# An eight-core encoder layer: the squares of the first norm are summed by TensorE chunk by chunk, and the first group's products run in another order

**Profile.** The page is one execution under the profiler, slowest core; times in us unless marked ns, Lnnn a source line. Parts: engine busy times, 40 slices in busy tenths (PEclk is TensorE's granted clock), DMA queues, the critical chain, the costliest instruction groups (busy, mean ns, idle before and its releaser), DMA issues.

```text
span 951.8 us, 15953 instructions; the slowest of 8 cores (942.7 to 951.8 us)
## 1 busy us (share of the span) xinstructions
PE 895.8 (94%) x6599; PEld 847.5 (89%) x6599; DVE 612.4 (64%) x764; ACT 445.4 (47%) x658; POOL 300.3 (32%) x193
## 2 busy tenths in 40 slices
PE   2869999999999999999999799999999999989996
PEld 1759999999999999999999799999999987557784
DVE  4998665745666465564675846654484945369983
ACT  5435544345444444444463333433531555478662
POOL 1692564444546355322300000000302510046341
PEclk9879999999999999999999799999999999999998
DMA  9004546485465753324598465555533555559990
GB/s 267 10 1 133 153 148 209 149 244 168 133 224 166 212 167 134 124 77 164 168 255 252 150 199 159 177 191 181 175 123 135 177 177 221 188 209 325 326 322 22
DMA packets 45687, 166.89 MB, mean 175 GB/s; under 512 B 6408, under 2 KB 7984, under 8 KB 33840
## 3 DMA queue, kind: packets, MB, share of 16 engines
q1 hardware_dynamic: 45584, 165.87, 54.6%
q0 software_dynamic: 32, 0.01, 0.0%
HBM read 133.30 MB, written 32.57 MB: 174 GB/s over the span
## 4 chain that ended last, share of the span: by engine, by line
PE 75%; DVE 9%; DMA 6%; ACT 2%; POOL 2%; issue 1%; POOLq 0%; DVEq 0%; ACTq 0%
PE ps L786 23%; PE ps L787 22%; PE ps L788 22%; DVE lo L1928 4%; DMA raw<-in_w_slabs_dram 3%; POOL x_sum L2012 2%; DVE h L1667 2%; DMA d_in<-wd_dram 1%; DMA a_in<-act_dram 1%; PE ps L1096 1%; ACT hi L1491 1%; PE ps L1111 1%; PE ps L902 1%; DVE x_lo L1610 1%; DVE d_lo L1654 1%
## 5 line engine op out<-in xcount | busy, mean ns | idle before, releaser
L786 PE MATMUL ps<-x_hi,w_hi 128*128 128x260 f32 x1232 | 354.8, 288 | 14.8 <-DVE w_lo L1615 7.3
L787 PE MATMUL ps<-x_lo,w_hi 128*128 128x260 f32 x1232 | 351.7, 285 | 0.0
L788 PE MATMUL ps<-x_hi,w_lo 128*128 128x260 f32 x1232 | 350.5, 284 | 0.0
L786 PEld LDWEIGHTS ps<-x_hi,w_hi 128*128 128x128 f32 x1232 | 235.0, 191 | 18.6 <-DVE w_lo L1615 7.8
L788 PEld LDWEIGHTS ps<-x_hi,w_lo 128*128 128x128 f32 x1232 | 236.0, 192 | 0.0
L787 PEld LDWEIGHTS ps<-x_lo,w_hi 128*128 128x128 f32 x1232 | 235.4, 191 | 0.0
L786 PE MATMUL ps<-a_hi,d_hi 128*128 128x260 f32 x616 | 178.1, 289 | 9.7 <-DVE h L1667 4.6
L788 PE MATMUL ps<-a_hi,d_lo 128*128 128x260 f32 x616 | 177.1, 288 | 0.0
L787 PE MATMUL ps<-a_lo,d_hi 128*128 128x260 f32 x616 | 177.0, 287 | 0.0
L1624 DVE TENSOR_TENSOR c<-c,ps 128x520 f32<-128x520 f32 x160 | 108.4, 691 | 88.9 <-PE ps L788 88.6
L1615 DVE TENSOR_TENSOR w_lo<-ps,w_hi 128x512 fp32r<-128x512 f32 x140 | 96.0, 686 | 66.2 <-ACT w_hi L1238 66.2
(11 more groups left out here) (231 smaller groups left out, 1318.2 us busy)
## 6 DMA issues: line engine op xcount, KB each, us to landing
raw<-in_w_slabs_dram SPq DMA_DIRECT2D x33, 1024.0 KB, 9.8
a_in<-act_dram SPq DMA_DIRECT2D x35, 520.0 KB, 5.2
act_dram<-c SPq DMA_DIRECT2D x11, 1040.0 KB, 8.6
wd_raw<-in_w_down_dram SPq DMA_DIRECT2D x11, 1024.0 KB, 9.5
wd_dram<-wd_sum SPq DMA_DIRECT2D x11, 1024.0 KB, 10.9
w_raw<-in_w_gate_dram SPq DMA_DIRECT2D x10, 1024.0 KB, 5.7
w_raw<-in_w_up_dram SPq DMA_DIRECT2D x10, 1024.0 KB, 6.1
d_in<-wd_dram SPq DMA_DIRECT2D x20, 512.0 KB, 4.1
```

The lines of the kernel that those rows point to most:

```text
L786: pe.matmul(o, wh, xh, start=first, stop=False)
L787: pe.matmul(o, wh, xl, start=False, stop=False)
L788: return pe.matmul(o, wl, xh, start=False, stop=last)
```

**Timings so far.**

| what | value |
|---|---|
| three runs | 961.99, 956.30, 956.33 us; median 956.33 us |
| profiled execution | 953.76 us; its span on the slowest core (core 4) 951.8 us |
| spans of the 8 cores | 942.7 to 951.8 us |
| busy on core 4: PE, DVE, ACT, POOL | 895.8, 612.4, 445.4, 300.3 us |
| the chain of waits between 0 and 90 us, shares of those 90 us | POOL x_sum 19.1%, DVE x_lo 7.0%, PE's three matmul lines 19.0%, POOL w_sum 5.6% |

**Computes.**

```python
h = concat([meta_tokens, x])                       # 1040 rows x 1024
# rmsnorm(x, g) = x * rsqrt(mean(x * x, axis=-1) + 1e-6) * g
h = h + 0.5 * swiglu(rmsnorm(h, g_ffn1), w1_gate, w1_up, w1_down)   # DFF = 2816
n = rmsnorm(h, g_mix)
h = h + concat(swa_mixer(n @ w_in), mla_mixer(n @ w_in)) @ w_o
h = h + 0.5 * swiglu(rmsnorm(h, g_ffn2), w2_gate, w2_up, w2_down)
return rmsnorm(h, g_final)[:, 16:]
```

**Modification.** The squares of each half of the columns are no longer added by VectorE and GpSimd before TensorE sums over the partitions: TensorE sums each of the 8 chunks and accumulates in PSUM, 5 matmuls of one column for each chunk, 40 for each half where there were 5. For the second half these stand between the chunks of steps 0 and 1. The order of the first group's products goes from 1, 2, 5, 6, 3, 7, 4 to 1, 2, 3, 6, 7, 5, 4. VectorE norms the blocks with k = 1 of the second half first, since product 3 reads only `b[1, 1]`, and GpSimd forms the sums for 5 and 6 in turns, chunk by chunk. The weight sums for product 3 move ahead of all operand sums on GpSimd. Banks of PSUM and places in SBUF change with that.

```diff
 PRODUCTS = (1, 2, 6, 7, 5, 3, 4)
-HEAD = (1, 2, 5, 6, 3, 7, 4)
+HEAD = (1, 2, 3, 6, 7, 5, 4)
 W_PLAIN = {1: (0, 0), 2: (0, 1), 4: (1, 1)}
 W_SUMS = {5: ((1, 0), (1, 1), ALU.add), 6: (5, (0, 0), ALU.subtract), 3: ((0, 1), 6, ALU.subtract),
           7: ((0, 0), (1, 0), ALU.subtract)}
-SUM_ORDER = (5, 6, 7, 3)
+SUM_ORDER = (5, 6, 3, 7)
...
           5: (((1, 1), (1, 0)), ((0, 1), (0, 1))), 3: (((0, 1), (0, 1)),), 4: (((1, 0), (1, 0)),)}
-HEAD_ADDS = {**{m: tuple((c, c) for c in TARGETS[m]) for m in (6, 7, 3, 4)},
-             2: C_ADDS[2], 5: (((0, 1), (1, 0)), ((1, 1), (1, 0)))}
+HEAD_ADDS = {2: C_ADDS[2], 3: (((0, 1), (1, 0)),), 6: (((0, 1), (0, 1)), ((1, 0), (1, 0))), 7: (((1, 0), (1, 0)),),
+             5: C_ADDS[5], 4: C_ADDS[4]}
...
-        b_at = {(0, 0): x_at[7], (0, 1): x_at[7] + x_bytes, (1, 0): x_at[4] + x_bytes, (1, 1): x_at[3] + x_bytes}
+        b_at = {(0, 0): x_at[7], (0, 1): x_at[7] + x_bytes, (1, 0): x_at[4] + x_bytes, (1, 1): x_at[5]}
         b = {kj: sb(f"b{kj[0]}{kj[1]}", [P, KH, HT], at=a) for kj, a in b_at.items()}
-        x_sum_at = {5: x_at[3], 6: x_at[7], 7: x_at[7] + x_bytes, 4: x_at[4] + x_bytes}
+        x_sum_at = {5: x_at[5] + x_bytes, 6: x_at[7], 7: x_at[7] + x_bytes, 4: x_at[4] + x_bytes}
...
-        sq_in = [sb(f"sq_in{k}", [P, HT], at=(c_places[2] + 4 * HT * k if k < 2 else x_at[6] + x_bytes + 4 * HT * (k - 2)))
-                 for k in range(DC - 2)]
-        sum_in = [sb(f"sum_in{k}", [P, HT], at=c_places[2] + 8 * HT + 4 * HT * k) for k in range(2)]
+        sq_in = [sb(f"sq_in{k}", [P, HT], at=(c_places[2] + 4 * HT * k if k < 4 else x_at[6] + x_bytes + 4 * HT * (k - 4)))
+                 for k in range(DC)]
...
         SUM_AT = {key: n for n, key in enumerate(SUMS)}
+        X_SUM_ORDER = [(m, c) for c in range(KH) for m in (5, 6)] + [(m, c) for m in (7, 4) for c in range(KH)]
+        SUM_COUNT = {key: n + 1 for n, key in enumerate(X_SUM_ORDER)}
...
         PLACE_OF = {5: 0, 6: 1, 3: 1, 7: 2}
+        HEAD_PLACE = {5: 0, 6: 1, 3: 2, 7: 2}
         def sum_place(g, x, m):
             k = LOADS.index((g, x))
-            if k in (1, len(LOADS) - 1):
-                return w_sum[(3 if k == 1 else 6) + PLACE_OF[m]]
-            return w_sum[PLACE_OF[m]]
+            if k < 2:
+                return w_sum[3 * k + HEAD_PLACE[m]]
+            return w_sum[(6 if k == len(LOADS) - 1 else 0) + PLACE_OF[m]]
...
-            bank = 2 * (s % 3)
+            bank = 4 * (s % 2) if s < 4 else 2 * (s % 3)
             return ps[:, bank:bank + 2, 0:HP]
         def normed_count(kj, c):
             k, j = kj
-            return DC * j + KH * k + c + 1
+            return DC * j + KH * (1 - k if j else k) + c + 1
         def wait_x(eng, m, c):
             if m in X_SUMS:
-                eng.wait_ge(s_x_sum, KH * X_SUMS.index(m) + c + 1)
+                eng.wait_ge(s_x_sum, SUM_COUNT[m, c])
...
-            def norm1_sum(j):
-
-                pe.wait_ge(s_xadd[0], (7, 10)[j])
-                pe.wait_ge(s_ones, 1)
+            def norm1_sum(j, c):
+
+                if c == 0:
+                    pe.wait_ge(s_ones, 1)
+                pe.wait_ge(s_xsq, DC * j + c + 1)
+                for i in range(HT // X_TILE):
+                    m = pe.matmul(ps[0:X_TILE, sum_bank[j], i:i + 1], sq_in[c][:, i * X_TILE:(i + 1) * X_TILE], ones[:, 0:1],
+                                  start=c == 0 and i == 0, stop=c == DC - 1 and i == HT // X_TILE - 1)
+                if c == DC - 1:
+                    m.then_inc(s_xsum, 1)
+
+            def norm1_spread(j):
+
+                pe.wait_ge(s_xdiag, j + 1)
                 if j:
                     pe.wait_ge(s_n, DC)
-                for i in range(HT // X_TILE):
-                    m = pe.matmul(ps[0:X_TILE, 7, i:i + 1], sum_in[0][:, i * X_TILE:(i + 1) * X_TILE], ones[:, 0:1],
-                                  start=True, stop=True)
-                m.then_inc(s_xsum, 1)
-
-            def norm1_spread(j):
-
-                pe.wait_ge(s_xdiag, j + 1)
...
                 pe.wait_ge(s_w_lo, s + 1)
-                if s >= 3:
-                    pe.wait_ge(s_copy, counts["copies"][s - 3])
-                    if counts["adds"][s - 3]:
-                        pe.wait_ge(s_add, counts["adds"][s - 3])
+                if s == 4:
+                    pe.wait_ge(s_xstd, 2)
+                elif s >= 2:
+                    before = s - 2 if s in (2, 3, 5) else s - 3
+                    pe.wait_ge(s_copy, counts["copies"][before])
+                    if counts["adds"][before]:
+                        pe.wait_ge(s_add, counts["adds"][before])
...
                                    x_hi[m][:, c, cols], x_lo[m][:, c, cols], c == 0, c == KH - 1)
+                    if s < 2:
+                        norm1_sum(1, KH * s + c)
...
-            norm1_sum(0)
+            for c in range(DC):
+                norm1_sum(0, c)
             pe.wait_ge(s_g_in, 32)
             norm1_spread(0)
             for s in range(len(STEPS)):
                 product(s)
-                if s == 1:
-                    norm1_sum(1)
...
                     act.wait_ge(s_x[KH * j + c // 2], 16)
-                if c < 2:
-                    dst = sum_in[c]
-                    if j:
-                        act.wait_ge(s_xsum, j)
-                else:
-                    dst = sq_in[c - 2]
-                    if j:
-                        act.wait_ge(s_xadd[0], c - 1)
-                act.activation(dst[:], h[:, c, j * HT:(j + 1) * HT], ACT.Square).then_inc(s_xsq, 1)
+                if j and c == 0:
+                    act.wait_ge(s_xsum, 1)
+                act.activation(sq_in[c][:], h[:, c, j * HT:(j + 1) * HT], ACT.Square).then_inc(s_xsq, 1)
             def norm1_std(j):
                 act.wait_ge(s_xsum, j + 1)
                 n = HT // X_TILE
                 if j:
                     act.wait_ge(s_xrstd, j)
-                act.activation(small[0:X_TILE, 0:n], ps[0:X_TILE, 7, 0:n], ACT.Sqrt, bias=eps[0:X_TILE, 0:1],
+                act.activation(small[0:X_TILE, 0:n], ps[0:X_TILE, sum_bank[j], 0:n], ACT.Sqrt, bias=eps[0:X_TILE, 0:1],
                                scale=1.0 / D).then_inc(s_xstd, 1)
             def x_high(m, c):
                 wait_x(act, m, c)
-                if m == 3:
-                    act.wait_ge(s_x_sum, KH * X_SUMS.index(6) + c + 1)
-                    act.wait_ge(s_x_lo, KH * HEAD.index(5) + c + 1)
                 if m == 7:
-                    act.wait_ge(s_x_sum, KH * X_SUMS.index(4) + c + 1)
+                    act.wait_ge(s_x_sum, SUM_COUNT[4, c])
                     act.wait_ge(s_x_lo, KH * HEAD.index(6) + c + 1)
                 if m == 4 and c == 0:
-                    act.wait_ge(s_w_lo, STEP_OF[0, 1, 7] + 1)
+                    act.wait_ge(s_w_lo, STEP_OF[0, 1, 5] + 1)
...
-            operand_at = {2: 5, 3: 6, 6: 3, 8: 7, 10: 4}
+            operand_at = {2: 3, 3: 6, 6: 7, 8: 5, 10: 4}
...
             dve.memset(eps[:], EPS).then_inc(s_ones, 1)
-            for c in (*range(2, DC - 1), None, DC - 1):
-                norm1_add(0, c)
-
...
                 norm1(0, c)
-                if c >= 5:
-                    norm1_add(1, (6, 7, None)[c - 5])
             for c in range(KH):
                 x_low(2, c)
-            operand_at = {3: 6, 6: 3, 8: 7, 10: 4}
+            operand_at = {3: 6, 6: 7, 8: 5, 10: 4}
...
                 if s == 2:
+                    norm1(1, KH)
+                    for c in range(KH):
+                        if c + 1 < KH:
+                            norm1(1, KH + c + 1)
+                        x_low(3, c)
                     for c in range(KH):
                         norm1(1, c)
-                    for c in range(KH):
-                        norm1(1, KH + c)
-                        x_low(5, c)
...
-            for c in range(2, 6):
-                norm1_add(c)
-            for m in (5, 6):
+            for m in (5, 6, 3):
                 for x in range(2):
                     w_sums(0, x, m)
-            operand(5)
+            for m, c in X_SUM_ORDER[:2 * KH]:
+                operand(m, c)
             for x in range(2):
                 w_sums(0, x, 7)
-            operand(6)
-            operand(7)
-            for x in range(2):
-                w_sums(0, x, 3)
-            operand(4)
+            for m, c in X_SUM_ORDER[2 * KH:]:
+                operand(m, c)
```

More of the change, by code:

```diff
@@ L420, in hybrid_layer @@
         s_vb_mm, s_vb, s_vb_out = sem("s_vb_mm"), sem("s_vb"), sem("s_vb_out")
-        s_xsq, s_xadd, s_xsum, s_xstd, s_xrstd = sem("s_xsq"), sems("s_xadd", 2), sem("s_xsum"), sem("s_xstd"), sem("s_xrstd")
+        s_xsq, s_xsum, s_xstd, s_xrstd = sem("s_xsq"), sem("s_xsum"), sem("s_xstd"), sem("s_xrstd")
         s_xdiag, s_xspread = sem("s_xdiag"), sem("s_xspread")
@@ L508, in hybrid_layer @@
         down_bank = (6, 2, 4, 0)
+        sum_bank = (7, 2)
         IN_PSUM = 2 * len(PRODUCTS)
@@ L1568, in link @@
                 dve.wait_ge(s_chain, chained[0])
```

(26 more changed lines are left out.)

**After the run.** Run time went up by 1.7%.

The changed kernel takes 975.16 us (median of five runs) beside 958.56 us for the kernel before on the same chips; the ratio is 1.0166, with a 95% interval of 1.0145 to 1.0188. That is outside the forecast range of 952 to 968 us. Some executions, of either kernel, run some per cent longer with one die at a lower granted clock; such slow runs are in the medians, but every ratio compares fast runs alone. The profiled execution took 973.84 us, and that of the kernel before 953.76 us, so the two traces lie 20 us apart where the medians lie 16.6 us apart.

What follows compares the result with a forecast made beforehand. The second norm, then GpSimd's operand sums, bound the head: 1 + 5.5 - 3 = 3.5 us later for that chain, with six products behind it the head ends near 92 us, 3 us later. Forecast 959.5 us, between 952 and 968.

Steps and rivals of the forecast that it cites:

- The step that failed: Steps 0 and 1: eight chunks of 0.7 us matmuls plus a 1.07 us sum, from about 20.5 us, end near 35 us, some 1 us later.
- the sum for the first half: Front of the head: eight chunk sums on TensorE, about 12 us, begun near 5.5 us, end near 16 us as before.
- The strongest way to be slower: Steps 0 and 1: TensorE stays slow, 3.3 us a chunk, second norm 12 us later, 970 us; slower by over 1%: 0.14.
- What lies behind the second norm: GpSimd's operand sums: 5.5 us of VectorE operations ahead, 2.98 us of weight sums gone; chain ends about 3.5 us later, near 75.5 us.

**Why the prediction was wrong, and what was right in it.**

**The main cause of the outcome.** The kernel is 1.7% slower because the sums of squares on TensorE are matmuls of a single column, and with them between the products' matmuls TensorE stayed at its 1.2 GHz level for 28 us, although it was busy all the time. Steps 0 and 1 took 24.6 us instead of 9.4 us, and the first half's sum 14.0 us (eight chunks at the 1.07 us of the fast rate are 8.6 us). With nothing changed but the columns streamed in each of these matmuls, 96 instead of 1, in both halves, the kernel took 960.58 us and its ratio fell from 1.0166 to 1.0012 (0.9989 to 1.0035). So 1.5% of the 1.7%, about 15 us, hangs on the number of columns alone. The Trainium skill (TensorE: Matmul & The Clock Gate) says in its section on the HAM clock gate that "the default state is throttled, and activity releases the throttle". The traces agree as far as the products go: before, the rate rose some 6 us after step 0 began. They also show what being busy in the profile is not: with PE at 15.50 of 15.50 us the rate did not rise, and in a piece of 40 one-column matmuls begun at the fast rate the granted clock fell to 0.50 while PE was busy for every microsecond.

**The step that failed.** The prediction took a chunk of steps 0 and 1 (six matmuls of products and one sum) at the fast rate, 0.7 us and 1.07 us, and had the eight end near 35 us, 1 us later than before. They took 3.07 us each and ended at 52.5 us. The 1.07 us had been read from a sum that ran behind two dense products, when TensorE was already fast; in its new place nothing had made it fast. Nor did the six matmuls start fast before: in the kernel before they stood 0.22 us apart for the first 6 us of step 0. The same error stands in the sum for the first half. It was to end near 16 us as before, and ended at 21.7 us, 1.75 us a chunk from 7.7 us on. About 2 us of this is the load: on the cores compared the first square ran at 6.90 instead of 4.90 us. That is a difference of cores and not of kernels, as over the eight cores it comes between 4.4 and 7.2 us in both traces, with medians of 5.3 and 5.4 us.

**Two sums that do not close.** Eight chunks of about 12 us in all, begun near 5.5 us, end at 17.5 us and not near 16 us. Steps 0 and 1 were let begin at about 20.5 us, for which no row stands: step 0 began at 22.19 us before, with its sum ending near 16 us. With 22.2 us for a start the same chunks would have ended near 36.4 us. Neither slip explains the miss.

**The strongest way to be slower was this one.** It named TensorE staying at its slower rate through steps 0 and 1, with 3.3 us a chunk, the second norm 12 us later and 970 us. The mechanism and the price of a chunk (3.07 us measured) were right, but it was given as the exception, with 0.14 for slower by over 1%, and it left the first half's sum at its old end. Step 0 began 5.7 us later than before on the slowest cores (2.3 us by the medians of the eight), steps 0 and 1 took 15.2 us more, and the second norm came 17.6 us (medians) to 18.4 us later instead of 12 us. Eight chunks from the start near 20.5 us would end near 46.5 us; step 0 began at 27.9 us, and they ended at 52.5 us.

**What lies behind the second norm was nearly right.** The forecast had GpSimd's chain of operand sums start 5.5 us later after the norm and lose 2.98 us of weight sums, and the head lose about 3 us in all, 1 us of it ahead of the norm. Measured, its first sum began 6.3 us after the norm where it began 0.8 us after it before, so 5.4 us later. Counted from the start of the second norm, GpSimd's chain ends after 33.5 us in the changed kernel and after 32.4 us in the one before, 1.1 us later instead of 2.5 us: the eight sums taken in turns needed 12.0 us instead of 12.5 us, and the weight sums for product 7 and the last four sums 0.5 us less each. The second group's first copy comes after 48.0 and 47.2 us.

**The new order had a cost ahead of the norm that was not in the sum.** With the squares of both halves added by VectorE and GpSimd again, so that only the new order was left, the kernel took 961.11 us, with a ratio of 1.0021 (0.9998 to 1.0044): a loss of up to 4 us or none, and not the main cause. In that trace the second norm still starts 3.5 us later than before (medians of the eight cores), and some 2 us of it stand in VectorE's four low parts ahead of the norm: they took 4.7 to 5.8 us beside product 3's weight sums on GpSimd, and 2.5 to 3.6 us before, when GpSimd formed these later. In the changed kernel TensorE's sums end so late that this is hidden.

**How the loss divides.** With the second half's squares added by VectorE and GpSimd again the ratio was 1.0048, so the second half's sums cost 1.2%, 11 us. With the first half's back as well it was 1.0021, so the first half's cost 0.3%, some 2.6 us, and the order the remaining 0.2%. These two small parts lie within each other's intervals; the second norm's start, by the medians of the eight cores, gives the same division: 11.5, 2.6 and 3.5 us. Placing the second half's sums behind step 1 instead of between its chunks gave 970.32 us: it left steps 0 and 1 the rise to the fast rate, but the sums themselves, 10.4 us in one piece, then stood alone in front of step 2 and lost the rate again.

**What to carry to other kernels.**

Price work that moves to TensorE at the rate that holds where it goes, read from the spacing of equal matmuls there, not at the rate of the place it was read from. Reductions done as matmuls of one column can cost twice: their own time, and the fast rate of the dense matmuls around them. Where such sums have to run beside dense work, letting each matmul stream more (equal) columns can be free or better: here 96 columns instead of 1 took 1.5% off the kernel. Even so the change did not pay: with 96 columns in both halves the ratio to the kernel before was 1.0012. Only 1, 96 and 260 columns were tried, so how few would do stays open.

**What the runs showed of the hardware.**

- A matmul of 96 columns costs no more than one of a single column with the same 104 weight columns, at the fast rate: ten records (five matmuls) take 1.07 us in both forms. At the slower rate they take 1.77 us with one column and 1.92 us with 96.
- PE's busy share says nothing of its rate: 15.50 us busy of 15.50 us at 1.2 GHz. In the first 56 us of the changed kernel the granted clock read 1.00 throughout, while the matmuls stood 0.22 us apart; a fall was shown only after a rise: 0.60 and 0.50 in the piece of 40 one-column matmuls, and 0.50 between 35.3 and 38.4 us in the kernel before.
- Four of VectorE's low parts (128x520) took 2.52 us on the five cores of the kernel before where GpSimd was idle throughout, 3.60 us on the three where it was still adding weights at their start, and 4.7 to 5.8 us on all eight cores of the kernel with the new order alone, where it added weights beside them. No run changed this alone, so that the one slows the other is read from traces.
